# The first norm's factor applied behind the input projection, with other load and table places at the start

## What was changed

- VectorE and ScalarE no longer norm x before the projection: they split x times the gain. The squares are taken after the first three chunks are split, and the sum over channels follows chunk 2's products.
- The factor of a token, 1/sqrt(mean + eps), is applied behind the products. For q and k it drops out of their own norm, whose eps is corrected instead (`token_eps`); v takes it as ScalarE's scale when it is copied token-major; the pool's input takes it on GpSimd; the gates' logits take it on VectorE (`gates_scaled`, four times 128x1024), and the gates' bias moves into the sigmoid, which is now 16 instructions of 128x256 and not 4 of 128x1024.
- Chunk 0 is loaded ahead of x; x comes in four pieces; the constants are loaded after x has been split.
- TensorE's warming products take a tile set to 1 and no longer wait for the constants (9 in place of 11).
- The table of the square root is loaded at the very start, the one of Silu after tile 10, the one of Exp after tile 13.

```diff
 SP
-            sp.dma_start(x_flat, xT).then_inc(S("x_landed"), 16)
+            load(W_IN, ins["w_in"], 0)
+            for p in range(4):
+                sp.dma_start(x_flat[:, 512 * p:512 * p + 512], xT[:, 512 * p:512 * p + 512]).then_inc(x_landed[p], 16)
 ACT
-            act.dma_start(kept[:, :], consts[:, 0:KEPT]).then_inc(S("kept_landed"), 16)
-            act.wait_ge(S("x_landed"), 16)
+            act.wait_ge(S("pads_zero"), 1)
+            act.activation(warm[:, :], mixb[:, 0, 0:1], ACT.Sqrt)
+            split(0)
             act.wait_ge(S("vec_landed"), 16)
-            load_sqrt()
             for k in range(KT):
-                square(k, sq)
-            for j in range(AHEAD):
-                split(j)
-            norm(0)
+                act.wait_ge(x_landed[k // 2], 16)
+                act.activation(x_hi[:, k], xres[:, k], ACT.Copy, scale=V("norm_mix_g", 1, k)).then_inc(S("norm_hi"), 1)
+                if k == 5:
+                    split(1)
+            split(2)
+            act.dma_start(kept[:, :], consts[:, 0:KEPT]).then_inc(S("kept_landed"), 16)
...
+            for k in range(KT):
+                square(k, mixed)
...
+                if j == 2:
+                    token_stds()
+                if j == 10:
+                    act.wait_ge(S("kept_landed"), 16)
+                    modulation_input()
...
+                    act.wait_ge(S("norm_y"), KT)
+                    for t in range(2):
+                        m = act.activation(qk_rstd[:, 16 * t:16 * t + 16], bank[2][:, 16 * t:16 * t + 16], ACT.Sqrt, bias=token_eps[:, t:t + 1],
+                                           scale=1.0 / 64)
...
+                        act.activation(v_tok[:, t], bank[6 + t][:, :], ACT.Copy, scale=token_rstd[:, t:t + 1]).then_inc(S("v_tok"), 1)
+                    act.activation(warm[:, :], V("eps"), ACT.Exp)
...
+                act.wait_ge(S("gates_scaled"), n + 1)
+                for j in range(4 * n, 4 * n + 4):
+                    m = act.activation(gates[:, j], gates[:, j], ACT.Sigmoid, bias=V("b_gate", 1, j))
 DVE
-            sum_squares(0, sq)
             split(0)
-            norm(0, V("norm_mix_g", 8))
-            for j in range(1, AHEAD):
-                split(j)
+            dve.wait_ge(S("vec_landed"), 16)
+            for k in range(KT):
+                dve.wait_ge(x_landed[k // 2], 16)
+                dve.wait_ge(S("norm_hi"), k + 1)
+                dve.scalar_tensor_tensor(x_lo[:, k], xres[:, k], V("norm_mix_g", 1, k), x_hi[:, k].bitcast(F32), ALU.mult, ALU.subtract)\
+                   .then_inc(S("norm_lo"), 1)
+                if k == 5:
+                    split(1)
+            split(2)
+            sum_squares(0, mixed)
...
+            def gates_scaled(n):
+                dve.wait_ge(S("tile_taken"), 16 + 4 * n + 4)
+                g = gates[:, 4 * n:4 * n + 4]
+                dve.tensor_tensor(g, g, rstd.rearrange("p (a t) -> p a t", a=1).broadcast_to([P, 4, TOK]), ALU.mult)\
+                   .then_inc(S("gates_scaled"), 1)
...
+                if j == 3:
+                    token_factors()
+                if j in (21, 25, 29):
+                    gates_scaled((j - 21) // 4)
...
+            gates_scaled(3)
 POOL
+            pool.wait_ge(S("norm_y"), KT)
+            own.after(pool.tensor_tensor(upool[:, :, 16:272], upool[:, :, 16:272],
+                                         rstd.rearrange("p (a t) -> p a t", a=1).broadcast_to([P, 4, TOK]), ALU.mult))
 PE
-            pe.wait_ge(S("kept_landed"), 16)
-            keep_busy(6, 5)
-            sum_summed(1, sq)
-            keep_busy(6, 6)
+            pe.wait_ge(S("pads_zero"), 1)
+            for _ in range(9):
+                pe.matmul(bank[6][:, 0:TOK], mixb[:, 0, 0:P], mixb[:, 0], start=True, stop=True)
...
+                if j == 2:
+                    pe.wait_ge(S("kept_landed"), 16)
+                    pe.wait_ge(S("norm_sum"), 1)
+                    pe.matmul(bank[7][:, 0:TOK], ones, mixed[:, 0], start=True, stop=True)
+                    for t in range(2):
+                        m = pe.matmul(bank[7][:, TOK + t:TOK + t + 1], mixed[:, 0, t * P:t * P + P], ones[:, 0:1], start=True, stop=True,
+                                      skip_group_check=True)
+                    m.then_inc(S("norm_ssq"), 1)
```

More of the change, by code:

```diff
@@ L262, in build @@
         rstd = A(TOK)
+        token_rstd, token_eps = A(2), A(2)
         upad = tiles(A(2 * 258), 2, 258)
@@ L414, in build @@
         ada_landed = [S(f"ada_landed{s}") for s in range(ADA_SLOTS)]
+        x_landed = [S(f"x_landed{p}") for p in range(4)]
         block = ctx.enter_context(nc.Block())
@@ L446, in ada_load @@
                 sp.dma_start(place, ins["ada"][n]).then_inc(ada_landed[s], 16)
-            sp.dma_start(x_flat, xT).then_inc(S("x_landed"), 16)
+            load(W_IN, ins["w_in"], 0)
+            for p in range(4):
+                sp.dma_start(x_flat[:, 512 * p:512 * p + 512], xT[:, 512 * p:512 * p + 512]).then_inc(x_landed[p], 16)
             for b in range(W_OUT):
-                load(W_IN + b, *((ins["w_in"], b) if b < BRANCH else (ins["w_branch"], b - BRANCH)))
+                if b:
+                    load(W_IN + b, *((ins["w_in"], b) if b < BRANCH else (ins["w_branch"], b - BRANCH)))
                 if b in (12, 14, 16):
@@ L534, in _, with token_stds, modulation_input @@
             act.dma_start(vec[:, :], packed).then_inc(S("vec_landed"), 16)
-            act.dma_start(kept[:, :], consts[:, 0:KEPT]).then_inc(S("kept_landed"), 16)
-            act.wait_ge(S("x_landed"), 16)
+            act.wait_ge(S("pads_zero"), 1)
+            act.activation(warm[:, :], mixb[:, 0, 0:1], ACT.Sqrt)
+            split(0)
             act.wait_ge(S("vec_landed"), 16)
-            load_sqrt()
             rstd_, y_ = rstd, mixed
             for k in range(KT):
-                square(k, sq)
-            for j in range(AHEAD):
-                split(j)
-            norm(0)
+                act.wait_ge(x_landed[k // 2], 16)
[4 more added lines that the diff above has]
+            act.dma_start(kept[:, :], consts[:, 0:KEPT]).then_inc(S("kept_landed"), 16)
             act.dma_start(arena[:, 0:NCONST - KEPT], consts[:, KEPT:NCONST]).then_inc(S("consts_landed"), 16)
             act.dma_start(wpool[:, :, :].rearrange("p a b -> p (a b)"), wpool_d).then_inc(S("table_landed"), 16)
-            act.activation(csil[:, :], V("c_2", 8), ACT.Silu).then_inc(S("c_wide"), 1)
-            act.wait_ge(S("c_wide"), 1)
             for k in range(KT):
-                act.activation(c_wide[:, k], ones[:, 0:32], ACT.Copy, scale=csil[:, k:k + 1]).then_inc(S("c_wide"), 1)
+                square(k, mixed)
+            def token_stds():
+                act.wait_ge(S("norm_ssq"), 1)
+                own.mark(act.activation(rstd[:, :], bank[7][:, 0:TOK], ACT.Sqrt, bias=V("eps"), scale=1.0 / D))
+                own.wait()
+                act.activation(token_rstd, bank[7][:, TOK:TOK + 2], ACT.Sqrt, bias=V("eps"), scale=1.0 / D).then_inc(S("norm_std"), 1)
+            def modulation_input():
+                act.activation(csil[:, :], V("c_2", 8), ACT.Silu).then_inc(S("c_wide"), 1)
+                act.wait_ge(S("c_wide"), 1)
+                for k in range(KT):
+                    act.activation(c_wide[:, k], ones[:, 0:32], ACT.Copy, scale=csil[:, k:k + 1]).then_inc(S("c_wide"), 1)
             def taken(b, dst, i=0, func=ACT.Copy, **kw):
@@ L594, in _ @@
                 else:
-                    m = act.activation(gates[:, j - 16], src, ACT.Identity, bias=V("b_gate", 1, j - 16))
+                    m = act.activation(gates[:, j - 16], src, ACT.Copy)
                 m.then_inc(S("tile_taken"), 1)
+                if j == 2:
[3 more added lines that the diff above has]
+                    modulation_input()
                 if j < 8 and j % 2:
@@ L601, in _ @@
                     act.wait_ge(S("qk_ssq"), 1)
-                    act.activation(qk_rstd, bank[2][:, 0:32], ACT.Sqrt, bias=V("eps"), scale=1.0 / 64).then_inc(S("qk_std"), 1)
+                    act.wait_ge(S("norm_y"), KT)
+                    for t in range(2):
+                        m = act.activation(qk_rstd[:, 16 * t:16 * t + 16], bank[2][:, 16 * t:16 * t + 16], ACT.Sqrt, bias=token_eps[:, t:t + 1],
+                                           scale=1.0 / 64)
+                    m.then_inc(S("qk_std"), 1)
                 if j == 13:
@@ L605, in _ @@
                         act.wait_ge(S("v_turned"), t + 1)
-                        act.activation(v_tok[:, t], bank[6 + t][:, :], ACT.Copy).then_inc(S("v_tok"), 1)
+                        act.activation(v_tok[:, t], bank[6 + t][:, :], ACT.Copy, scale=token_rstd[:, t:t + 1]).then_inc(S("v_tok"), 1)
+                    act.activation(warm[:, :], V("eps"), ACT.Exp)
                 for h in range(HEADS):
@@ L630, in _ @@
             for n in range(4):
```

(30 more changed lines are left out.)

## The program it belongs to

```python
def rmsnorm(x, g):
    return x * rsqrt(mean(x * x, -1) + 1e-6) * g

h = rmsnorm(x, norm_mix_g)
q, k, v, u_pool, gate_logits = split(h @ w_in, [512, 1024, 1536, 2048])   # w_in: 1024 x 4096
q, k = (rotary(rmsnorm(heads(t), g)) for t, g in ((q, q_norm_g), (k, k_norm_g)))
attn = softmax(causal(q @ k.T / 8)) @ v
pooled = scale * ((trailing_mean(u_pool) - u_pool) @ w_pool)
gates = sigmoid(gate_logits + b_gate)
x = x + (gates[0] * (attn @ w_a) + gates[1] * (pooled @ w_p)) @ w_out
```

## Baseline

| | |
|---|---|
| time, median of 3 (lowest to highest) | 1446.97 us (1446.4 to 1447.8) |
| the profiled execution | 1447.89 us |
| its span | 1446.0 us |
| PE busy | 1402.9 us, 97% |
| DVE busy | 1010.2 us, 70% |
| ACT busy | 819.2 us, 57% |
| POOL busy | 352.7 us, 24% |

### Its profile

One profiled execution on the slowest core, in us unless ns is written; L12 is line 12 of the kernel. 1 busy time (PEld: TensorE's weight loads), 2 busy tenths in 40 slices (PEclk: granted clock), 3 DMA queues, 4 the chain that ended last, 5 costly groups with the idle time before them and its releaser, 6 DMA issues.

```text
span 1446.0 us, 31352 instructions
## 1 busy us (share of the span) xinstructions
PE 1402.9 (97%) x11768; PEld 1304.9 (90%) x11768; DVE 1010.2 (70%) x1843; ACT 819.2 (57%) x1548; POOL 352.7 (24%) x179
## 2 busy tenths in 40 slices
PE   7999999999999989999999999999999999999997
PEld 6989989999979978889999999999998888888885
DVE  5488667878776667669982988888865555555554
ACT  5445546556556684555444557777765544554553
POOL 0030000000000193047885017777760000000000
PEclk9999999999999999999999999999999999999999
DMA  6547466667734300344555554444456555555551
GB/s 239 193 157 267 171 233 214 239 233 257 269 117 150 114 3 4 131 177 161 183 182 190 175 175 161 158 151 160 161 171 208 191 195 194 189 194 196 190 191 56
DMA packets 68372, 253.00 MB, mean 175 GB/s; under 512 B 7584, under 2 KB 7840, under 8 KB 67488
## 3 DMA queue, kind: packets, MB, share of 16 engines
q1 hardware_dynamic: 67104, 245.40, 49.9%
q10 hardware_dynamic: 1152, 5.98, 1.1%
HBM read 249.25 MB, written 2.10 MB: 174 GB/s over the span
## 4 chain that ended last, share of the span: by engine, by line
PE 87%; DVE 6%; ACT 3%; issue 2%; POOL 1%; DMA 0%; ACTq 0%; DVEq 0%; POOLq 0%
PE bank L2175 24%; PE bank L1621 18%; PE bank L1622 17%; PE bank L1623 17%; PE bank L1985 2%; PE bank L2139 1%; PE bank L2140 1%; DVE w_lo L935 1%; ACT w_hi L505 1%; DVE arena L956 1%; POOL arena L1598 1%; PE bank L2123 0%; DVE arena L953 0%; PE bank L1671 0%; DMA vec<-in_vec 0%
## 5 line engine op out<-in xcount | busy, mean ns | idle before, releaser
L1621 PE MATMUL bank<-x_pair,w_hi 128*128 128x256 f32 x2120 | 616.5, 291 | 9.1 <-DVE x_pair L1109 2.2
L1622 PE MATMUL bank<-x_pair,w_hi 128*128 128x256 f32 x2120 | 600.9, 283 | 0.0
L1623 PE MATMUL bank<-x_pair,w_lo 128*128 128x256 f32 x2120 | 600.6, 283 | 0.0
L505 ACT ACTIVATE w_hi<-raw 128x1024 fp32r<-128x1024 f32 x416 | 437.8, 1053 | 192.0 <-PE bank L2175 167.6
L935 DVE TENSOR_TENSOR w_lo<-raw,w_hi 128x1024 fp32r<-128x1024 f32 x297 | 364.1, 1228 | 217.0 <-ACT w_hi L505 213.7
L1621 PEld LDWEIGHTS bank<-x_pair,w_hi 128*128 128x128 f32 x2120 | 407.5, 192 | 19.6 <-issue 5.7
L1622 PEld LDWEIGHTS bank<-x_pair,w_hi 128*128 128x128 f32 x2120 | 408.1, 193 | 0.4
L1623 PEld LDWEIGHTS bank<-x_pair,w_lo 128*128 128x128 f32 x2120 | 407.5, 192 | 0.0
L1573 POOL TENSOR_TENSOR w_lo<-raw,w_hi 128x1024 fp32r<-128x1024 f32 x119 | 285.9, 2403 | 242.2 <-ACT w_hi L505 168.2
L2175 PE MATMUL bank<-w_hi,x_pair 128*128 128x512 f32 x1016 | 272.0, 389 | 0.0
L2175 PEld LDWEIGHTS bank<-w_hi,x_pair 128*128 128x128 f32 x1016 | 190.7, 188 | 39.5
(11 more groups left out here) (321 smaller groups left out, 1470.5 us busy)
## 6 DMA issues: line engine op xcount, KB each, us to landing
raw<-in_u SPq DMA_DIRECT2D x128, 512.0 KB, 3.2
raw<-in_v SPq DMA_DIRECT2D x128, 512.0 KB, 4.3
raw<-in_w_in SPq DMA_DIRECT2D x54, 512.0 KB, 3.8
arena<-in_ada SPq DMA_DIRECT2D x48, 512.0 KB, 4.8
raw<-in_w_up SPq DMA_DIRECT2D x44, 512.0 KB, 4.6
raw<-in_w_down SPq DMA_DIRECT2D x22, 512.0 KB, 3.7
raw<-in_w_out SPq DMA_DIRECT2D x16, 512.0 KB, 4.0
raw<-in_w_q SPq DMA_DIRECT2D x16, 512.0 KB, 3.2
```

Source lines behind the costliest of these rows:

```text
L505: act.activation(w_hi[:, s], raw[:, s], ACT.Copy).then_inc(hi_ready, 1)
L1621: pe.matmul(o, w, xh, start=start, stop=False, skip_group_check=True)
L1622: pe.matmul(o, w, xl, start=False, stop=False, skip_group_check=True)
L1623: return pe.matmul(o, wl, xh, start=False, stop=stop_, skip_group_check=True)
```

## Timing with the edit

The kernel needs nearly the same time, 0.24% less.

The changed kernel takes 1442.9 us (median of 14 runs, 1440.12 to 1445.59) against 1446.13 us before (14 runs, 1445.23 to 1447.8): a ratio of 0.9976, 95% interval 0.9968 to 0.9983. It is 3.2 us faster, where some 10 us were forecast.

What follows compares the result with a forecast made beforehand. The prediction took the kernel to be bound by latency first and by TensorE afterwards where the change acts. It summed 1447 - 11.5 + 1.5 + 1 - 0.9 to about 1437 us, 8 times in 10 between 1433.5 and 1441.

Steps and rivals of the forecast that it cites:

- 10 us won at the start: First weight chunk: used up at some 12.5 us against 24.15 us, 11.5 us less, of which 1.5 us is given back.
- a late low part: Start: chunk 3's low part queues behind VectorE's three additions; with the half clock, 1.5 us given back.
- The forecast's terms for the end of the first chunk: Chunk 1 landing at 8.5, ScalarE 1.05, VectorE 1.23, two low parts 0.8, three products 0.5: some 12.5 us.
- The 1.5 us given back for other reasons: Start: products with gaps may bring the half clock, and chunk 3's low part queues behind VectorE's additions: 1.5 us.
- 0.9 us from a square root that needs no new table: Before the q/k factors: the square root no longer needs its table again, about 0.9 us won.
- perhaps 1 us given back in the stage with attention: Where VectorE is fullest: four gate multiplications (1.2 us each) on VectorE and one on GpSimd add perhaps 1 us.
- the sigmoids come well ahead of their use: Gates: the sigmoids are done well before they are needed; no time was set down for them.
- at worst about 1450 us: VectorE's additions in its fullest stretch hold up splits, the start stays slow: about 1450 us; slower given 0.03.

Runs made afterwards that it cites:

- the three moves together: Changed kernel with Exp's table load put back before the first exponential, GpSimd begun one tile later and the gates' multiplications behind the loop: 1440.8 us.

## Afterwards

### Why the prediction was wrong

**Forecast: 10 us won at the start (11.5, less 1.5 for the clock and for a late low part). Nearly right in size, by luck in part.** The first weight chunk (512 KB, split into a high and a low part) was used up at 14.18 us in place of 24.15 us, 10.0 us earlier. The forecast's terms for the end of the first chunk add up to 12.1 us and not to the 12.5 us that it names. What made it 14.2 us is that chunk 1 landed at 10.4 us and not at 8.5 us, and both engines split it ahead of the last two parts of x, as forecast. The 1.5 us given back for other reasons happened to cover that: in this profile TensorE kept its full clock after the gaps and waited for no late low part up to the ninth tile. The sum over the channels, forgotten in the forecast, cost another 0.8 us: its products now stand between chunks 2 and 3 on TensorE (20.06 to 20.86 us) and no longer in front of all products. At the ninth tile of the projection the profiled changed kernel was ahead of the profiled kernel before by 8.9 us; this is its lead. In both profiles of kernels with the changed start in which TensorE kept its full clock the lead there was 8.8 to 8.9 us; in the five with a stretch at half the clock between 10 and 18 us it was 7.5 to 8.4 us. The kernel before has such a stretch as well (0.83 of the full clock from 20 to 30 us), so the lower figures compare like with like. Among the four of them with the first weight chunk loaded first the lead goes with the start of chunk 1's split: 9.87 us gave 8.4 us, 10.87 us gave 7.5 us. With x loaded ahead of the first weight chunk the kernel took 1442.7 us, the same: the order of the loads did nothing. What is left is the norm off the path; x in four pieces and the square root's table loaded at the start came with it, and no run separates them.

**Forecast: 0.9 us from a square root that needs no new table. Too high.** The wait of 0.9 us is gone, and the lead rose by 0.75 us up to the 11th tile, but 0.5 us of it went again between the 13th and the 14th, behind a new wait of 0.2 us for VectorE and, for the rest, for a reason that stays open. From the 9th to the 16th tile 0.27 us were won, or 0.28, in every kernel measured.

**Forecast: perhaps 1 us given back in the stage with attention. This is the step that failed.** It was 4.35 us, and it is the main cause of the miss: of a lead of 9.13 us at the 16th tile of the projection 4.78 us were left at the last one, as TensorE's waits between them grew from 2.2 to 6.2 us. The forecast sized it by what VectorE gets on top where it is busiest, and not by which instruction is waited for there. The runs showed three things, each on the chain from a weight chunk's split over VectorE and ScalarE to the rows of a head that TensorE waits for:
- Exp's table, loaded early on ScalarE (1.28 us and a dummy instruction), stands in front of a weight chunk's split that the scores of head 0 wait for: about 1.5 us. With the load put back to where VectorE's maxima cover it, the kernel took 1441.95 us, and the stage lost 2.89 us in place of 4.35. The forecast had looked at the table of the square root alone.
- The first of VectorE's multiplications of the gates: 1.15 us. With them moved behind the projection the kernel took 1441.8 us, and the drop of 1.15 us between the 23rd and 24th tile was gone. This is the one that the forecast had named, at about the right size.
- GpSimd's multiplication of the pool's input, 2.82 us long, during which a VectorE addition of 0.69 us took 2.77 us: 1.7 us. With Exp's load put back and the multiplication kept, 1.74 us were lost from the 16th to the 23rd tile; in a kernel that leaves it out and also moves the gates' multiplications, which cost nothing up to there, 0.01 us. That kernel took 1439.2 us and lost nothing up to the last tile (a lead of 7.78 us at the 16th, of 7.77 us at the last). Delaying GpSimd by one tile, with nothing else moved, only shifted the loss to another head (1443.5 us); with the other two moved, the multiplication kept and begun a tile later, 1.8 us were lost and the kernel took 1440.8 us. The forecast named this multiplication and gave it no price of its own.

The Trainium skill, page "SBUF — State Buffer", section "SBUF: two separate sides", says of the port pair of VectorE and GpSimd: "The shared pair is an **exclusive lock**, not a bandwidth split". It names VectorE's operations in a two-port mode as those that want it, and those with two inputs in SBUF while GpSimd reads SBUF too. This trace agrees: the addition of two SBUF tensors ended 0.56 us behind GpSimd's instruction (75.85 after 75.29 us), which is about its own length, and the small multiplication ended with GpSimd's next one (77.73 after 77.71 us), while the operation with one input in PSUM took its usual 0.54 us beside GpSimd.

**Forecast: the sigmoids come well ahead of their use. Right:** even with all four multiplications of the gates in one piece of 4.62 us behind the projection, TensorE had no wait there that the changed kernel hasn't.

**Forecast: at worst about 1450 us, if VectorE's additions in its fullest stretch held up the splits and the start stayed slow. It did not come:** the start was 10 us faster, and what VectorE got on top in that stretch cost 1.15 us.

**From the lead to the time.** A lead of 4.8 us at the last tile and a gain of 3.2 us in the medians differ by 1.6 us. The profiled changed kernel had its full clock at the start, which is worth 0.5 to 1.4 us of lead (8.9 against 7.5 to 8.4 us), and the profiled kernel before was itself 1.8 us over its median. The other profiles point the same way: in the other kernel that kept its full clock at the start the lead at the last tile is 1.6 us above the gain too, in the five that did not it is 0.3 to 0.9 us above. That the 1.6 us are such stretches is argued from these profiles and not shown: the timed runs leave no profile, only a mean clock of 0.988 to 0.994.

### What to carry to other kernels

Time won at the start of a kernel bound by TensorE is kept only if nothing is added further on to a chain that TensorE waits for: here 4.35 of 9.13 us went that way. So look, at each place where the change puts work, at which wait ends last there and who stands behind it in the same queue, not at the busy share. An instruction added on GpSimd can hold VectorE up: here one of 2.4 to 2.8 us cost 1.7 us, and delaying it by a tile saved nothing. A table load by hand belongs where its engine waits for another anyway; ahead of a split that others wait for, the load of 1.28 us cost 1.5 us here.

### What had not been expected

- GpSimd's instructions stretch as well: its multiplication took 2.40 us with Exp's load put back, 2.82 us in the changed kernel and 3.18 us when begun a tile later. That this is what VectorE ran beside it is likely and not shown.
- Behind TensorE's wait of 3.8 us the granted clock fell: 0.59 of full from 80 to 84 us. With that wait at 1.5 us it fell at 84 us, behind the next one of 2.2 us, and in three kernels not at all in this stage (GpSimd a tile later, the three moves together, GpSimd's multiplication left out). A wait of 1.42 us was followed by the half clock in the kernel before, one of 1.44 us with the multiplication left out was not. The half clock cost little there, as TensorE then waited less for the next head.
- The table load of 1.28 us is followed by the next ScalarE instruction with no gap (65.08 + 1.28 us, next start 66.37 us). The Trainium skill, page "ScalarE: Activation LUTs", section "What ACT_TABLE_LOAD costs", gives about 1283 ns for the load, which agrees, and about 2.66 us for a switch with its drain; this trace shows 1.29 us from the start of the load to the start of the first exponential, and the measurement decides.
